# Softmax of a hybrid encoder layer: exponentials kept in the scores' PSUM bank, division from PSUM into SBUF

### What is the reference?

```python
def _mla_attend(q_nope, q_rope, q_pos, k_nope, k_rope, v, k_pos):
    s = (jnp.einsum("bqhd,bkhd->bhqk", q_nope, k_nope)
         + jnp.einsum("bqhr,bkr->bhqk", q_rope, k_rope)).astype(jnp.float32) * MLA_SCALE
    visible = (k_pos[None, :] // CHUNK) <= (q_pos[:, None] // CHUNK)
    s = jnp.where(visible[None, None], s, NEG_INF)
    p = jax.nn.softmax(s, axis=-1).astype(v.dtype)
    return jnp.einsum("bhqk,bkhd->bqhd", p, v)
...
def _mem_attend(q, k, v):
    s = jnp.einsum("bqhd,bkhd->bhqk", q, k.astype(q.dtype)).astype(jnp.float32) * MEM_SCALE
    p = jax.nn.softmax(s, axis=-1).astype(q.dtype)
    return jnp.einsum("bhqk,bkhd->bqhd", p, v.astype(q.dtype))
```

### What does the change do?

The exponentials are written over the scores in their PSUM bank instead of into SBUF. VectorE's division reads them there and writes the probabilities into SBUF. The next head's scores therefore wait for the division (`p_ready`) instead of the exponentials (`exp_ready`).

```diff
@@ softmax (ScalarE)
-                        ins = e.activation(p_sb[r, att["pcols"][t]:att["pcols"][t] + nk],
-                                           banks[r, bank, col:col + nk], ACT.Exp, scale=att["scale"],
+                        a = banks[r, bank, col:col + nk]
+                        ins = e.activation(a, a, ACT.Exp, scale=att["scale"],
                                            bias=stats[r, 1, t:t + 1], accum_out=stats[r, 2, t:t + 1])
@@ score (TensorE)
-                        wait(e, exp_ready, h0_ + h, i, 4)
+                        wait(e, p_ready, h0_ + h, i, 4)
@@ normalise (VectorE)
                         a = p_sb[h % 2][r, att["pcols"][t]:att["pcols"][t] + nk]
-                        ins = e.tensor_scalar(a, a, stats[r, 3, t:t + 1], None, ALU.mult)
+                        ins = e.tensor_scalar(a, banks[r, bank, col:col + nk], stats[r, 3, t:t + 1], None, ALU.mult)
```

### What does the profiler show before the change?

One profiled execution on the slowest core, in us unless ns is written; L12 is line 12 of the kernel. 1 busy time (PEld: TensorE's weight loads), 2 busy tenths in 40 slices (PEclk: granted clock), 3 DMA queues, 4 the chain that ended last, 5 costly groups with the idle time before them and its releaser, 6 DMA issues.

```text
span 3064.5 us, 52140 instructions
## 1 busy us (share of the span) xinstructions
PE 3034.0 (99%) x20520; PEld 3007.1 (98%) x20520; DVE 1120.4 (37%) x1999; ACT 1121.5 (37%) x1459; POOL 2113.7 (69%) x1321
## 2 busy tenths in 40 slices
PE   9999999999999999999999999999999999999998
PEld 8999999999999999999999999999999999999997
DVE  7844334434422567755611020215222222122213
ACT  6333333333333425435333333334333333333333
POOL 9876666666666857645866666667666666666665
PEclk9999999999999999999999999999999999999999
DMA  7555554555555663323454554545554445444453
GB/s 236 181 152 171 171 168 152 170 171 171 169 170 163 193 220 123 106 76 99 134 156 151 152 150 147 150 144 152 152 151 148 147 150 151 148 147 150 151 150 117
DMA packets 243460, 471.90 MB, mean 154 GB/s; under 512 B 14801, under 2 KB 35857, under 8 KB 241297
## 3 DMA queue, kind: packets, MB, share of 16 engines
q1 hardware_dynamic: 240752, 455.66, 48.6%
q10 hardware_dynamic: 2592, 14.62, 1.3%
HBM read 451.28 MB, written 18.94 MB: 153 GB/s over the span
## 4 chain that ended last, share of the span: by engine, by line
PE 94%; DVE 2%; POOL 2%; ACT 1%; DMA 1%; issue 0%; SPq 0%; POOLq 0%; DVEq 0%; ACTq 0%
PE banks L486 28%; PE banks L488 28%; PE banks L487 27%; POOL wlo L446 2%; PE banks L510 2%; PE banks L512 2%; PE banks L511 2%; PE banks L1405 1%; PE banks L1430 1%; PE banks L524 0%; PE banks L525 0%; PE banks L526 0%; PE banks L1358 0%; PE banks L1346 0%; PE banks L1279 0%; PE banks L1421 0%
## 5 line engine op out<-in xcount | busy, mean ns | idle before, releaser
L446 POOL TENSOR_TENSOR wlo<-raw,whi 128x1024 fp32r<-128x1024 f32 (+4 forms) x1278 | 2080.7, 1647 | 925.4 <-ACT whi L438 924.9
L438 ACT ACTIVATE whi<-raw 128x1024 fp32r<-128x1024 f32 (+3 forms) x837 | 865.1, 1037 | 1768.3 <-PE banks L488 1425.4
L486 PE MATMUL banks<-hhi,whi 128*128 128x320 f32 (+1 forms) x3880 | 1145.9, 309 | 1.6 <-issue 1.1
L487 PE MATMUL banks<-hlo,whi 128*128 128x320 f32 (+1 forms) x3880 | 1143.9, 309 | 0.0
L486 PEld LDWEIGHTS banks<-hhi,whi 128*128 128x128 f32 x3880 | 728.4, 188 | 2.5 <-issue 1.3
L487 PEld LDWEIGHTS banks<-hlo,whi 128*128 128x128 f32 x3880 | 728.7, 188 | 0.2
L488 PE MATMUL banks<-hhi,wlo 128*128 128x320 f32 (+1 forms) x3880 | 657.6, 309 | 0.2 <-POOL wlo L446 0.2
L488 PEld LDWEIGHTS banks<-hhi,wlo 128*128 128x128 f32 x3880 | 590.5, 188 | 0.4 <-POOL wlo L446 0.4
L486 PE MATMUL banks<-phi,whi 128*128 128x320 f32 x1408 | 416.6, 309 | 0.6 <-DVE silu_g L1862 0.6
L487 PE MATMUL banks<-plo,whi 128*128 128x320 f32 x1408 | 416.5, 309 | 0.0
L1821 DVE SCALAR_TENSOR_TENSOR x<-banks,x 128x320 f32<-128x320 f32 x412 | 173.5, 484 | 517.1 <-PE banks L488 517.1
(11 more groups left out here) (327 smaller groups left out, 2841.8 us busy)
## 6 DMA issues: line engine op xcount, KB each, us to landing
raw<-i_ffn_w_gate SPq DMA_DIRECT2D x176, 512.0 KB, 3.7
raw<-i_ffn_w_up SPq DMA_DIRECT2D x176, 512.0 KB, 3.7
raw<-i_ffn_w_down SPq DMA_DIRECT2D x176, 512.0 KB, 3.8
raw<-i_w_in SPq DMA_DIRECT2D x140, 512.0 KB, 3.7
raw<-i_w_post SPq DMA_DIRECT2D x80, 512.0 KB, 3.9
s_operators<-op ACTq DMA_DIRECT2D x8, 1254.0 KB, 5.7
op<-s_operators SPq DMA_DIRECT2D x8, 1254.0 KB, 5.9
raw<-i_w_uq SPq DMA_DIRECT2D x16, 384.0 KB, 3.3
```

What stands on the lines that cost most here:

```text
L438: e.activation(whi[:, c % SPL, 0:size], raw[:, slot, 0:size], ACT.Copy).then_inc(w_hi, 1)
L446: ins = e.tensor_tensor(wlo[:, c % SPL, s], raw[:, c % RAW, s], whi[:, c % SPL, s].bitcast(F32), ALU.subtract)
L486: e.matmul(out, wh[:, q, s], ahi[:, k + q, 0:cols], start=first and q == 0, stop=False)
L487: return e.matmul(out, wh[:, q, s], alo[:, k + q, 0:cols], start=False, stop=False)
```

### How long did it take before?

| | before |
|---|---|
| time, median of 3 runs | 3062.04 us (3061.87 to 3063.76) |
| profiled execution: its own time, span | 3066.25 us, 3064.5 us |
| TensorE matmul busy | 3034.0 us (99%) |
| VectorE busy | 1120.4 us (37%) |
| ScalarE busy | 1121.5 us (37%) |
| GpSimd busy | 2113.7 us (69%) |
| chain that ended last | PE 94%, DVE 2%, POOL 2%, ACT 1%, DMA 1% |
| attention passes | about 1211 to 1450 us of the span |

### What was expected?

TensorE, busy 99% of the span, was taken as the bound, so only its gaps count. A memory-pass gain of 1.6 to 3.3 us against a 3.4 us loss left between 1.8 us lost and nothing: 3062.8 us, range 3058.5 to 3067.

### Faster or slower?

Change in run time: +0.26%.

The changed kernel takes 3072.32 us (median of 7 runs, 3070.81 to 3078.64) against 3063.21 us (7 runs, 3061.87 to 3071.99): ratio 1.0026, 95% interval 1.0016 to 1.0036, some 9 us slower. The profiled execution took 3078.64 us itself, 6 us above that median, so more than the change is in this trace.

What follows compares the result with a forecast made beforehand.

Steps and rivals of the forecast that it cites:

- The step that failed: the memory pass: Memory pass: division from PSUM about 1.2 us instead of 6.06, head 0's transposes about 1.9 us earlier; gain 1.6 to 3.3 us.
- the prediction's own terms: Memory pass: head 0's scores stretch 1.5 us later, head 3's wait 1.4 longer, 1.1 of it replaced; later passes lose 3.4.
- the credited gain: Memory pass: about 1.6 to 3.3 us gained, up to 1.7 us of it open, if the slow clock goes too.
- The waits it foresaw: Memory pass: scores after head 0's division start about 1.5 us later; head 3's scores wait 1.4 us longer.
- way to the other side: New gaps each lower TensorE's clock, five times 1.7 us on top, about 3071 us; slower by over 0.2%, chance 0.08.
- nothing else is moved: Whole kernel: no other work shifts, weights and their splits keep their order; no loss counted for it.
- The looped and the last pass: Head 3's scores lose 0.8 us in each of three looped passes, head 1's 1.0 in the last; loss 3.4 us.
- The size of the division from PSUM: VectorE's division reading PSUM: about 1.2 us for three operations, like the three maxima that read PSUM.

### Why was the prediction wrong?

**Main cause.** The scores of the next head now wait on TensorE until VectorE has divided. With that wait moved alone, exponentials and division left in SBUF, the kernel took 3081.96 us, 0.56% over the kernel before (interval 0.36 to 0.77%), so the wait by itself is enough to make the kernel slower; the whole change costs 0.26%. The traces show where: compared by the second trace of each kernel, the attention passes grew by 9.0 us, 5.3 us in the memory pass (58.4 against 53.1 us) and 3.7 us in the four passes behind it (177.9 against 174.2 us). The medians differ by 9.1 us, and by 9.3 us when both kernels were timed again (3074.73 against 3065.40 us). That 9.0 and 9.1 meet so closely is in part luck: the spans of these two traces differ by 11.6 us, and the other 2.6 us lie ahead of attention (see "Open").

**The step that failed: the memory pass.** The prediction credited the change with 1.6 to 3.3 us here, mostly for removing a 3.4 us wait before head 0's transposes, caused by a division of 6.06 us. A second trace of the kernel before, and one with the change in the latent heads only, which leaves this pass alone, have no such wait: the division takes 2.14 and 2.15 us, and the pass 53.1 us in both, not 58.3. There was nothing to win back in them. How often the long division falls in a timed execution is not known; one of three traces of the unchanged pass has it. Without this credit the prediction's own terms come to a loss of about 5.2 us (1.5 before head 1's scores, 0.3 at head 3's, 3.4 behind), or about 3067 us. The execution's own time did not give the stall away. 3066.25 us was 4.2 us over the median of the three runs known then, but later runs of the same kernel had medians of 3065.40 and 3065.91 us, and the execution without the stall took 3064.04 us, only 2.2 us less, though its memory pass was 5.2 us shorter.

**The changed pass was 58.4 us long where the forecast meant 55.0 to 56.7** (58.3 less the credited gain). The waits it foresaw came nearly as sized. Head 1's scores wait 1.78 us (1.5 foreseen) where the kernel before had none. Head 3's wait went from 1.15 to 2.79 us, 1.6 longer (1.4 foreseen), and the wait behind it of 1.05 us vanished. What was missing from the sum is what came on top, of two kinds: a lowered clock, which the prediction had only as its way to the other side, and a copy, which it had ruled out with "nothing else is moved". After one of the new gaps the granted clock fell (0.83 from 1220 to 1230 us): in the second trace of the changed kernel head 1's scores to head 0's transposes took 4.35 us, against 2.71 where the clock stayed, and the same scores 2.72 us instead of 1.56. And a copy of the rotated keys took 5.2 us beside GpSimd in both traces of the changed kernel, after which the last transposes waited 1.4 to 1.5 us; the stretch from head 2's transposes to the end of the pass was 26.6 instead of 24.7 us. The same copy took 0.8 us in the unchanged pass. With VectorE's maxima written to PSUM on top of the change, and with head 1's scores a chunk later, that late wait was absent, but head 3's scores to head 2's transposes took 7.0 and 5.7 us instead of 4.0, at a clock that had fallen behind head 3's gap. The pass was slow in all four traces of the changed kernel and its two variants (56.7 to 61.6 us against 53.1), by a varying mix of waits, lowered clock and late copy.

Account of the pass, second trace of each: first scores to first values +3.1, from there to head 3's scores +1.5, to head 2's transposes -1.2, to the end +1.9, together +5.3 us.

**The looped and the last pass: right.** 0.8 us for each looped pass and 1.0 for the last were forecast, 3.4 us; four waits of 0.83 (three times) and 0.94 us, 3.4 us in total, were measured, and the passes grew by 3.7 us, with the change in the latent heads only as well. The size of the division from PSUM was right too: 1.2 us forecast, 1.38 us (memory) and 1.18 us (latent) measured for three operations. With the wait moved but the division left in SBUF, the looped wait was 1.82 instead of 0.83 us: reading PSUM halves the new wait there, it does not cause it.

**The way to the other side** named in the prediction, each new gap lowering the clock for 1.7 us and 3071 us in all, came near in time (3072.32 us) by another sum, so that is luck. The clock fell at one gap of the memory pass in each trace of the changed kernel, at the cost of 1.6 us in the second, and at none of the four shorter gaps of 0.83 to 0.94 us. The rest is the waits themselves, the late copy (1.9 us), and a pass before the change that was 5.2 us shorter than the forecast took it to be.

**A wrong turn on the way.** In the first trace of the changed kernel the scaling of 128x3 maxima took 5.04 us ahead of the exponentials, which looked like the cause. It took 0.64 us in the second trace, of a run just as slow, and with the maxima written to PSUM, where it took 0.16 us every time, the kernel still took 3073.77 us.

**Open.** Which stall falls on which execution was not settled. The length of the stretch ahead of attention varies as well (first memory scores at 1211.4 and 1214.3 us in the two traces of before, 1216.7 and 1216.9 us in the changed kernel), though the change touches nothing there. Of the 2.6 us between the two second traces, about 1.7 us are a lowered clock behind a wait for `silu_g` (an estimate: 34% of the 5 us from 153 to 158 us, at a granted 0.66); the same stretch in the second trace of the changed kernel and of the kernel before, the granted clock third from the end:

```profile
153.00:156.00 3.00, 2.98 (x14) 2.98 (x15) 1.56 (x4) 2.21 (x2) 0.71 (x2) 0.66 0.51 169
```
```profile
153.00:156.00 3.00, 3.00 (x23) 3.00 (x22) 0.00 (x0) 1.32 (x2) 2.27 (x4) 1.00 0.27 98
```

All four traces of the changed kernel and its two variants have it, and none of the other four (the kernel before twice, the change in the latent heads only, the moved wait only). No run tells whether that is chance. Placing head 1's memory scores a chunk later shortened their wait from 1.78 to 0.51 us and the pass by 1.7 us in the trace, while the time (3073.78 us, 7.9 us above the kernel before) did not resolve it.

### What carries over to other kernels?

Before crediting a change with removing one long event, look whether operations of the same line take that long elsewhere, and take a second trace of the unchanged kernel: here one operation of 5.43 us stood among twelve with a median of 0.56 us, and the second trace did not have it. The profiled execution's own time is no test for such an event, since other stretches of it vary by as much. Where TensorE is 99% busy, moving a buffer's release from one step of a chain to the next costs up to the length of that step wherever the other engine's work was not already done, once per head placed that closely, and now and then a lowered clock on top. An operand moved to PSUM can make the step itself short and steady and still leave the kernel slower, if the step is newly waited for.

### What did the hardware show?

VectorE operations with source and result in SBUF took some 5 us where GpSimd ran without a break, and ended when its run ended. In the first trace of the changed kernel these are GpSimd's rows beside the 5.04 us scaling, which started at 1219.58 and ended at 1224.62 us:

```profile
1221.37 1.34 POOL L1189 TENSOR_TENSOR latlo<-past,lathi 128x512 fp32r<-128x512 f32 x1
...
1223.13 1.47 POOL L446 TENSOR_TENSOR wlo<-raw,whi 128x96 fp32r<-128x96 f32 x4
```

It ended with GpSimd's unbroken run (1224.60), after outlasting several of its instructions. The copy of 5.18 us at 1258.61 likewise ended at 1263.79, 0.1 us after such a run (2.27 us of `wlo` from 1261.38, to 1263.65). An unbroken run was not enough, though. In the second trace of the changed kernel the scaling, started at 1219.78, took 0.64 us beside the same sequence of instructions, which here ran on to 1229.20:

```profile
1223.38 5.82 POOL L446 TENSOR_TENSOR wlo<-raw,whi 128x96 fp32r<-128x96 f32 x12
```

What decides between the two is not shown. Divisions that read PSUM lay within 474 and 492 ns beside the same GpSimd work, where those that read SBUF took up to 5429 ns (count, then least, median and largest ns; the first line is of the changed kernel, the second of the kernel before):

```profile
L1982 DVE TENSOR_SCALAR mem_p<-banks,stats x12: 474/484/492, 1226.6 to 1254.4; 128x256 f32<-128x256 f32 x8, 64x256 f32<-64x256 f32 x4
```
```profile
L1982 DVE TENSOR_SCALAR mem_p<-mem_p,stats x12: 343/558/5429, 1219.0 to 1248.2; 128x256 f32<-128x256 f32 x8, 64x256 f32<-64x256 f32 x4
```

The Trainium skill, page "SBUF — State Buffer", section "SBUF: two separate sides", says that a VectorE operation in a two-port mode and a GpSimd operation take a shared pair of ports as an exclusive lock for one instruction, while the other blocks. These rows agree that VectorE is held up beside GpSimd, though none shows in which mode it ran; they differ on the length, since the held operation outlasted several GpSimd instructions, and there the measurement decides. The divisions that read PSUM were not held in any trace. They were steady rather than fast: in the latent heads their median was 424 ns, against 348 ns from SBUF.

A gap's length alone did not decide whether the clock fell. After 1.78 us without work the memory pass's scores took 2.72 us in the second trace of the changed kernel; with the maxima in PSUM they took the full-clock 1.56 us after 1.77 us, and 2.93 us after 2.94 us; after 2.79 us, in both traces of the changed kernel, they took 1.56 us. With the moved wait only, the clock fell behind the first looped wait of 1.82 us, and not behind the two of 1.81 us. Behind the gaps of 0.55 to 0.95 us before a latent head's scores no trace shows a fall.
